# Gated one-hot rows of the routing loop: six batches of sixteen made by ScalarE instead of VectorE

**Profiler page.** The page is one execution under the profiler, slowest core; times in us unless marked ns, Lnnn a source line. Parts: engine busy times, 40 slices in busy tenths (PEclk is TensorE's granted clock), DMA queues, the critical chain, the costliest instruction groups (busy, mean ns, idle before and its releaser), DMA issues.

```text
span 3027.3 us, 47212 instructions
## 1 busy us (share of the span) xinstructions
PE 2715.5 (90%) x17293; PEld 1756.0 (58%) x17459; DVE 2432.0 (80%) x4541; ACT 853.5 (28%) x1423; POOL 1268.7 (42%) x841
## 2 busy tenths in 40 slices
PE   8999999798967673489999999999999999999995
PEld 3666755547967663355555555555555555555552
DVE  3244544364999999669999999999999999989998
ACT  2333423311114443522222222222222222222220
POOL 2110000210000000046666666656677667766774
PEclk9999978599978985589999999999999999999998
DMA  4000010162002224599999999999999999999983
GB/s 151 22 15 15 15 70 15 58 224 96 1 1 88 108 111 164 236 323 351 360 356 335 354 352 352 337 349 350 331 340 345 343 331 343 339 334 336 339 328 136
DMA packets 262960, 685.26 MB, mean 226 GB/s; under 512 B 35624, under 2 KB 118184, under 8 KB 258352
## 3 DMA queue, kind: packets, MB, share of 16 engines
q0 software_dynamic: 110592, 402.70, 35.7%
q1 hardware_dynamic: 152240, 280.98, 26.5%
HBM read 624.89 MB, written 58.72 MB: 226 GB/s over the span
## 4 chain that ended last, share of the span: by engine, by line
PE 23%; issue 12%; DMA 10%; DVE 9%; POOL 2%; SPq 1%; ACT 0%; DVEq 0%; POOLq 0%; ACTq 0%
PE h_psum L1826 12%; PE o_psum L1844 11%; DMA early<-v_blocks,pick_index 6%; DMA fetched<-v_blocks,pick_index 3%; DVE wide L1717 2%; POOL early L1652 2%; DVE early L1713 1%; DVE early L1688 1%; DVE v_split L1699 1%; DVE wide L1705 1%; DMA fetched<-u_rows,pick_index 1%; DVE act_out L1676 1%; SPq L1552 1%; POOL fetched L1652 1%; DVE w_split L1680 1%
## 5 line engine op out<-in xcount | busy, mean ns | idle before, releaser
L1826 PE MATMUL h_psum<-early 128*128 128x384 bf16 (+1 forms) x6144 | 861.5, 301 | 32.2 <-DVE early L1688 23.9
L1844 PE MATMUL o_psum<-v_split,w_split 128*128 128x512 bf16 x3713 | 832.0, 382 | 46.2 <-DVE wide L1705 33.6
L1826 PEld LDWEIGHTS h_psum<-early 128*128 128x128 bf16 x6144 | 602.7, 98 | 290.5 <-issue 37.6
L1844 PEld LDWEIGHTS o_psum<-v_split,w_split 128*128 128x128 bf16 x3840 | 375.9, 98 | 482.5 <-DVE wide L1705 40.1
L1652 POOL DMA_INDIRECT early<-v_blocks,pick_index x320 | 491.4, 1536 | 229.0 <-DVE wide L1717 146.3
L1652 POOL DMA_INDIRECT early<-u_rows,pick_index x320 | 441.5, 1380 | 332.4 <-DVE dots L1713 212.0
L1717 DVE SCALAR_TENSOR_TENSOR wide<-early,dots,wide 128x1024 f32<-128x1024 f32 x320 | 402.4, 1283 | 44.5 <-DMA early<-v_blocks,pick_index 39.2
L1713 DVE CUSTOM_DVE_ANT_0 early<-early,wide 128x1024 f32<-128x1024 f32 x320 | 382.6, 1220 | 34.5 <-DMA early<-u_rows,pick_index 32.6
L1613 ACT ACTIVATE w_split<-act_out 128x640 bf16<-128x640 f32 x128 | 94.3, 736 | 637.5 <-DVE act_out L1676 544.7
L1600 ACT ACTIVATE act_out<-h_psum 128x384 f32<-128x384 f32 (+1 forms) x256 | 97.4, 432 | 610.2 <-PE h_psum L1826 553.8
L1100 PE MATMUL r_t_psum<-rt_x_t,early 128*128 128x128 f32 (+1 forms) x1920 | 237.8, 286 | 0.0
(11 more groups left out here) (200 smaller groups left out, 3096.5 us busy)
## 6 DMA issues: line engine op xcount, KB each, us to landing
early<-u_blocks SPq DMA_DIRECT2D x128, 512.0 KB
early<-v_blocks SPq DMA_DIRECT2D x128, 512.0 KB
gates<-wide SPq DMA_DIRECT2D x20, 2048.0 KB, 6.6
gate<-gates SPq DMA_DIRECT2D x32, 1280.0 KB
early<-w_query SPq DMA_DIRECT2D x8, 1024.0 KB, 5.8
att_w_raw<-w_fox SPq DMA_DIRECT2D x4, 1536.0 KB, 7.2
early<-u_rows,pick_index POOLq DMA_INDIRECT x320
early<-v_blocks,pick_index POOLq DMA_INDIRECT x320
```

Of the source, the lines that this page charges most:

```text
L1826: mm = pe.matmul(h_psum[k][:, half, 0:width * P], u_split[:, k, part, c], xs[:, first:first + width, xpart, c, :], start=(c == 0 and part ...
L1844: mm = pe.matmul(o_psum[(DENSE * p + t) % 2][:, half * 512:half * 512 + 512], w_split[:, p, q, part, t * P:(t + 1) * P], v_split[:, p, q, ...
```

**Old kernel.**

- median of 3 runs: 3020.27 us (3013.31 to 3024.82)
- the profiled execution: 3029.14 us, span 3027.3 us
- busy, share of the span: TensorE 90%, VectorE 80%, GpSimd 42%, ScalarE 28%
- mean granted TensorE clock: 0.934 of full speed
- VectorE's batches of gated one-hots: about 80, from about 925 to 1262 us of the span

**Computes.**

```python
s = jnp.einsum('thpc,hpnc->thpn', q, sub_keys)          # 8 heads, 2 halves, 128 keys each
top_s, top_i = lax.top_k(s, 16)
cand_s = top_s[:, :, 0, :, None] + top_s[:, :, 1, None, :]
cand_i = top_i[:, :, 0, :, None] * 128 + top_i[:, :, 1, None, :]
best_s, best_pos = lax.top_k(cand_s, 16)
idx = take_along_axis(cand_i, best_pos)
g = softmax(best_s)
h = gelu(einsum('thkd,td->thk', expert_u[idx], xb))
out = einsum('thk,thkd->td', g * h, expert_v[idx])
```

**Modification.** ScalarE makes the gated halves of the slots 2, 4, 7, 9, 12 and 15 of each dense tile but the last: for each of the 8 tokens two activations (Copy) of the 128 one-hot values with the token's gate as a scale, the whole f32 gate for the first half and the f32 remainder `low_gate_t` for the second. VectorE still makes the comparison of every slot. GpSimd computes `low_gate_t` with one more subtraction for each tile.

```diff
@@ -1032,6 +1032,7 @@
         keys_t = sb("keys_t", [P, P // 8, 2, 8], BF16)
         gates_t = sb("gates_t", [P, P // 8, 2, 8], BF16)
         gate_t = sb("gate_t", [P, P])
+        low_gate_t = sb("low_gate_t", [P, P])
         HOTS = 2
         BATCH = 8
 
@@ -1045,9 +1046,16 @@
         find_dve, picked_ready = sem("find_dve"), sem("picked_ready")
         table_made, high_made, gate_split, kept = sem("table_made"), sem("high_made"), sem("gate_split"), sem("kept")
         picks_turned, picks_copied = sem("picks_turned"), sem("picks_copied")
-        hot_made, summed_gates, g_copied = sem("hot_made"), sem("summed_gates"), sem("g_copied")
+        hot_made, hot_by_act, summed_gates, g_copied = sem("hot_made"), sem("hot_by_act"), sem("summed_gates"), sem("g_copied")
         stage_stored = [sem(f"stage_stored{k}") for k in range(2)]
         SLOTS = P // BATCH
+
+        ACT_SLOTS = (2, 4, 7, 9, 12, 15)
+        DVE_SLOTS = tuple(m for m in range(SLOTS) if m not in ACT_SLOTS)
+
+        def shared(d):
+
+            return not (isinstance(d, int) and d == DENSE - 1)
 
         def by_pair(row):
 
@@ -1122,7 +1130,12 @@
 
                 def gate_batch(d, m):
                     n = SLOTS * d + m
-                    pe.wait_ge(hot_made, n + 1)
+                    if not shared(d):
+                        pe.wait_ge(hot_made, len(DVE_SLOTS) * d + m + 1)
+                    elif m in ACT_SLOTS:
+                        pe.wait_ge(hot_by_act, len(ACT_SLOTS) * d + ACT_SLOTS.index(m) + 1)
+                    else:
+                        pe.wait_ge(hot_made, len(DVE_SLOTS) * d + DVE_SLOTS.index(m) + 1)
                     for four in range(BATCH // 4):
                         pe.wait_ge(g_copied, 2 * n + four + 1)
                         for j in range(4 * four, 4 * four + 4):
@@ -1201,6 +1214,19 @@
                         act.activation(stage[:, k, :, token:token + 4].rearrange("p h t -> p t h"),
                                        g_psum[four][:, :, :], ACT.Copy).then_inc(g_copied, 1)
 
+                def gate_batch(d, m):
+
+                    n, slot = SLOTS * d + m, m % HOTS
+                    act.wait_ge(high_made, n + 1)
+                    act.wait_ge(gate_split, d + 1)
+                    for j in range(BATCH):
+                        token = BATCH * m + j
+                        for part, gate in enumerate((gate_t, low_gate_t)):
+                            op = act.activation(hot[:, slot, 2 + part, j // 2, :, j % 2],
+                                                hot[:, slot, 0, j // 2, :, j % 2], ACT.Copy,
+                                                scale=gate[:, token:token + 1])
+                    op.then_inc(hot_by_act, 1)
+
                 def step(d, more=True):
                     s = d + GATHERED
                     act.wait_ge(picks_turned, d + 1)
@@ -1214,6 +1240,8 @@
                             copy_query(s + 1, UNITS_DONE[m] // 4 - 1)
                         if more and m in SCORES_SLOT:
                             copy_scores(s + 1, SCORES_SLOT.index(m))
+                        if m in ACT_SLOTS and shared(d - 1):
+                            gate_batch(d - 1, m)
                         copy_gates(d - 1, m)
                         if m == SOFTMAX_SLOT and not (isinstance(d, int) and d == DENSE):
                             softmax(s)
@@ -1255,6 +1283,9 @@
                 def step(d):
                     t = d + GATHERED
                     pool.wait_ge(picks_copied, d)
+                    pool.tensor_tensor(low_gate_t[:, :].rearrange("p (m n) -> p m n", n=BATCH),
+                                       gate_t[:, :].rearrange("p (m n) -> p m n", n=BATCH),
+                                       gates_t[:, :, 0], ALU.subtract)
                     pool.tensor_tensor(gates_t[:, :, 1], gate_t[:, :].rearrange("p (m n) -> p m n", n=BATCH),
                                        gates_t[:, :, 0], ALU.subtract).then_inc(gate_split, 1)
                     pool.wait_ge(gate_split, d)
@@ -1429,8 +1460,10 @@
                                       key_table[:, :, :].unsqueeze(1).broadcast_to([P, BATCH, N_KEYS, 2]),
                                       by_pair(keys_t[:, m].rearrange("p k n -> p (k n)")), ALU.is_equal
                                       ).then_inc(high_made, 1)
+                    if m in ACT_SLOTS and shared(d):
+                        return
                     dve.wait_ge(high_made, n + 1)
-                    if m == 0:
+                    if m in (0, DVE_SLOTS[0]):
                         dve.wait_ge(gate_split, d + 1)
                     dve.tensor_tensor(hot[:, slot, 2:4],
                                       hot[:, slot, 0].unsqueeze(1).broadcast_to([P, 2, BATCH // 2, N_KEYS, 2]),
```

**After the run.** Slower: a run takes 1.8% more time than it did.

| | before | after |
|---|---|---|
| median | 3021.56 us (4 runs) | 3075.27 us (4 runs, 3071.41 to 3081.7) |
| ratio | | 1.0178, 95% interval 1.0151 to 1.0206 |
| profiled execution, span | 3027.3 us | 3074.1 us |
| VectorE busy | 2432.0 us | 2403.0 us |
| ScalarE busy | 853.5 us | 966.1 us |

The kernel became slower by 54 us in the median. The two profiled executions differ by 46.8 us: the loop alone, from the first to the last key comparison, takes 53.9 us more, it begins 2.5 us earlier, and what lies behind it took 1770.3 us before and 1765.7 us after. VectorE did lose its 24 operations (29.0 us of busy time less; 30 were counted), and lost more by waiting.

What follows compares the result with a forecast made beforehand. The prediction took VectorE to bound the routing loop, with the expert stage starting only after it. From 3020 us it took 30 us of VectorE work and added 3 us for waits and GpSimd: 2993 us, range 2980 to 3014.

Steps and rivals of the forecast that it cites:

- VectorE sets the pace, and 24 operations leave it, 30 us: Routing loop: VectorE is the only engine near its limit; 24 operations at 1.25 us each leave its path, 30 us.
- I estimate 2.5 to 3.5 us: ScalarE's 16 small operations for one batch: at most 4.7 us at 0.29 each, 2.5 to 3.5 us as neighbours overlap.
- The chain ... is shorter than the two slots that the two buffers give: From key comparison to consumed batch: 3 + 1.1 us of matmuls, under two slots of VectorE (some 80 us over 16).
- 3 us for all waits: Allowance added to the sum: 3 us for waits in a step's last slots and for GpSimd's extra subtraction.
- ScalarE has room, 53 us of a step of 72: ScalarE's load in the loop after the change: 31 + 4 + 6 x 3 = 53 us of some 72.
- The strongest way to the other side: Batches of 4.7 us without overlap, in series with copies and matmuls, 7.8 us each: about 3068 us; slower had 0.06.

**Why the prediction was wrong.**

The forecast was 2993 us, faster by 28 us; measured were 3075.27 us, slower by 54 us (ratio 1.0178, 1.0151 to 1.0206), outside the range of 2980 to 3014.

**The main cause.** The 16 activations with which ScalarE makes one batch take 4.78 us, and they stand in series in a ring of ScalarE and TensorE: ScalarE copies batch m-1 out of PSUM, makes batch m, TensorE multiplies it and only then goes on with its queue, ScalarE copies it out. TensorE waits 133.0 us for the 24 batches, and 169.4 us in all where it had waited 127.4. The ring has become slower than VectorE, which the change relieved by 29 us and which now waits 93 us in the loop instead of 10; the loop takes 401.5 us instead of 347.6. With one activation for each batch in place of 16 and all else left as changed the kernel took 2993.38 us; with eight, 3024.91 us; with all 16, 3075.27 us. A batch of 2.46 us uses the whole relief up, and the 2.3 us beyond it are in the path in full, 2.40 us for each batch.

**VectorE sets the pace, and 24 operations leave it, 30 us: right.** VectorE's busy time fell from 2432.0 to 2403.0 us, and with one activation for each batch the kernel was 30 us faster than before. This was right as the price of the relief and wrong as a forecast of the time, since it holds only while VectorE stays the slowest.

**"I estimate 2.5 to 3.5 us" for ScalarE's batch: too low.** One activation takes 0.424 us and the next begins 0.29 us after it, so 16 take 4.78 us, just above the 4.7 us that were given as the bound without overlap. Two things were mixed up. The row of 292 ns was an activation out of PSUM without a pointer (an operand of 128 x 1) as its scale, and the new ones, from SBUF with a pointer and in steps of two elements, last 424 ns; and an overlap, put at 0.2 us from the copies of 1.09 us and here 0.13 us, was taken off the shorter duration. The Trainium skill, ScalarE: Activation LUTs, section What ACT_TABLE_LOAD costs, has this price: 280 ns + 0.833 ns for each element with a bias as a pointer of 128 x 1, 186 ns with immediates, about 93 ns for each such pointer, and an overlap of about 93 ns between neighbours. By that page a copy of 128 elements with one pointer is estimated at 387 ns, one every 294 ns. The trace agrees with the second number (0.29 us) and shows 424 ns for the first. How much of the difference to 292 ns is the pointer's, and how much comes from the source in SBUF or the steps of two, no run here shows.

**"The chain ... is shorter than the two slots that the two buffers give": this is the step that failed.** It set 3 us for ScalarE's batch and 1.1 us of matmuls against two slots of VectorE, and so took the buffers to hide the batch; the sum had 3 us for all waits. VectorE's waits grew by 83 us. Even at a batch of 2.46 us, just below the estimate, the kernel took 3024.91 us and not 2993. One tile's round of the loop shows the whole: 79.6 us from one tile's subtraction of the gates on GpSimd to the next tile's before (982.92 to 1062.47), 95.5 us after (1001.53 to 1097.06). The step compared the time of one batch with the depth of VectorE's buffers, as if VectorE were the only one who could be late. The number of buffers doesn't set the ring's pace: with a third one the kernel took 3082.29 us, TensorE waited 131.6 us for ScalarE, and VectorE's waits came to nearly the same sum (93.6 us), with 35.2 us of them now at the softmax. What counts is the ring's own round in a slot, and two things had been left out of it. The copies of batch m-1 (2.0 us) come before the batch in ScalarE's queue. And TensorE's queue is in order, so the queries of the next slots (2.0 us for each unit) start only behind the batch for which it waits. With 15 units of queries moved into the waits the kernel took 3043.01 us against 3076.43 us, 33 us less, and TensorE's wait for ScalarE's batches fell by 29.4 us; of the 30.9 us by which the loop got shorter, 12.8 us were shorter matmuls at a higher granted clock (0.78 for 0.75). Making the batch ahead of the copies of batch m-1 brought 17 us (3057.84 us); TensorE then waited 117.2 us for those copies.

**ScalarE has room, 53 us of a step of 72: too low, and beside the point.** In the round of 95.5 us it was busy 64.3 us, so it did have room. Free time of an engine doesn't help where it comes while that engine waits for the result of its own last batch: ScalarE waited 84.7 us for TensorE's sums (150.5 us before).

**The strongest way to the other side was the outcome.** It had 4.7 us for a batch (4.78 measured), in series with the copies and matmuls at 7.8 us, and 3068 us as the time, 7 us from the measured one. Slower stood at a chance of 0.06. Its series of copies, batch and matmuls was the right mechanism, without the queries behind them; that its number came so close is in part luck. It multiplied 292 ns without overlap, and the operations measured last 424 ns and do overlap, with nearly the same distance of 0.29 us.

**The TensorE clock.** In three stretches of 40 us, from 980 to 1100 us, the granted clock was 0.88 to 0.89 of full speed before and 0.70 to 0.81 after; over the whole loop it was 0.77 and 0.72. These are means between the two levels of 1.2 and 2.4 GHz. Between 900 and 1320 us the same matmuls of the gates, the queries and the key scores were busy 125.3, 111.2 and 15.6 us; before it was 119.5, 105.8 and 13.3. So at most 13.5 of the 54 us came by slower matmuls. The lower clock went with TensorE's waits: with one activation for each batch, where TensorE hardly waits for ScalarE (28.8 us), the three stretches had 1.00, 0.83 and 1.00. No run held the clock fixed, so that it follows from the waits, and its exact share, are not shown.

**What to carry to other kernels.**

Before work goes from the busiest engine to one with room, follow the work through the in-order queues of all the engines it touches: if the receiving engine also empties the buffers of its consumer, the new work stands in series with the consumer's whole queue, and here a deeper buffer at the producer changed nothing (a loop of 400.4 us for 401.5). Price many small operations by the nearest row's start-to-start distance with the same kinds of operands, and take the unfavourable bound as the case unless a row speaks against it. If such work must move, put the consumer's other work into the wait: that brought 33 us here, and still left the kernel at 3043.01 us, slower than before the change.

**What the runs showed of the hardware.**

- A ScalarE copy of 128 bf16 elements from SBUF, in steps of two elements and with its scale as a 128 x 1 operand, takes 424 ns and repeats every 0.29 us (16 in 4.78 us); a copy of 128 elements out of PSUM without such an operand takes 284 ns (five of them, bf16 out).
- GpSimd's subtraction for the low gates took 427 ns in the median of five before and 1409 ns after. The short and long ones part by what VectorE ran: all five that took 1.41 to 1.46 us in these two traces began while a key comparison of VectorE was running and ended 0.3 us behind it (1001.91 to 1003.32 us beside a comparison from 1001.61 to 1003.03), and the short ones began beside another operation or none, or just ahead of the comparison. The comparison lasted 1.42 us where such a subtraction had begun 0.08 to 0.09 us ahead of it, and 1.22 us in the median. VectorE waited 1.9 us for the subtraction in all.
- What follows the loop, the same code in every kernel here, took 1766 to 1776 us in the profiled executions of all eight. Differences below 10 us in the time can come from there and not from the edit.
